# 192 tokens' expert rows fetched instead of 128, 320 dense columns, and the second modulation on TensorE

## Chip, cores and metric

The kernel runs on one core of one Trainium2 chip. The metric is the device time of one execution in microseconds; the times shown are medians of runs. Engines: PE is TensorE's matmul and PEld its weight load, DVE is VectorE, ACT is ScalarE, POOL is GpSimd, SP is SyncE, whose queue starts most transfers. Lnnn is a line of the kernel.

## What is computed

The program is two blocks after each other on 512 tokens of 1024 features. The first (state-space scan, long convolution, output projection) ends in a mixture of 16384 tiny experts, the part that the change touches. The second has two layers of attention and feed-forward with a modulation each.

```python
q = (hb @ wq).reshape(PEER_BLOCK, PEER_HEADS, 2, PEER_DKEY // 2)      # 8 heads, 128 keys a side
s = jnp.einsum('thsd,snd->thsn', q, subkeys)
s1, i1 = lax.top_k(s[:, :, 0], 16);  s2, i2 = lax.top_k(s[:, :, 1], 16)
sc, ci = lax.top_k((s1[..., :, None] + s2[..., None, :]).reshape(128, 8, 256), 16)
idx = e1 * 128 + e2                                                   # 8 x 16 = 128 experts a token
gate = jax.nn.softmax(sc, axis=-1)
act = jax.nn.gelu(jnp.einsum('td,thkd->thk', hb, u_tab[idx])) * gate
out = jnp.einsum('thk,thkd->td', act, v_tab[idx])
# second block, for each layer i: six vectors for the tokens and for the context
sh1, sc1, gt1, sh2, sc2, gt2 = jnp.split(jax.nn.silu(cond) @ w_mod[i] + b_mod[i], 6, axis=-1)
```

## The kernel before

Everything is written out by hand for each engine (tensor_program, vector_program and so on); engines meet through counters, and the order of the code is the order of each engine's queue.

*Two ways through the experts.* For the first 384 tokens (DENSE) the experts are computed densely: all 16384 "up" products U against these tokens, GELU, times a gate that is zero but for 128 experts a token, and then "down" through V. For the last 128 tokens the chosen rows of both tables are fetched instead: 128 gathers from the first table (one row for each of 128 tokens, which lie on the 128 partitions; 512 KB a gather), then 128 from the second. TensorE has no part in these; VectorE reduces each fetched row against the token (L1952) and later adds each row of the second table, scaled, into an accumulator (L1962).

*Precision.* TensorE's operands are split in a rounded part and a remainder ("hi", "lo"), and a product is three matmuls (trio, L271 to L273). A weight tile of 128 x 1024 comes into a ring of six slots (L199, SyncE's queue, Ring.load: in a fixed order; a slot is free when the one who reads it last is done); ScalarE rounds it into one of eight pairs (L240), and POOL (L250, tiles before U17) or VectorE (L261) subtracts.

*Routing (tensor_route, vector_route, ...).* VectorE ranks the keys, ending at about 1063 us, while TensorE already makes U0 to U7 against the dense tokens. Then, for each block tt of 128 tokens, choose(tt) ranks the candidates, which costs VectorE a chain of some 60 instructions (L1641 to L1714); TensorE transposes the result (L1545), and the gates are spread: step u takes four tokens, makes marks o2 (VectorE, L1734) and o1 (dealt among POOL, ScalarE and VectorE by deal(), a planner's table of costs), and four matmuls (L1555) put the gates of four tokens into a bank; ScalarE copies it to a stage (L1811), and eight steps are stored to memory by one 2 MB transfer (SyncE, L3677). There are 96 steps in 12 chunks, NO = 4 buffers of marks. VectorE's generator choose(tt + 1) goes on by one piece a step. choose(3) is that of the gathered tokens; it ends in the row numbers (row16, L1708).

*The expert loop (tensor_experts, ...).* 64 groups gi of two tiles. In a group TensorE makes "up" for U(2gi+2) and U(2gi+3), each 24 matmuls of 384 columns, and "down" for V(2gi), V(2gi+1), each 18 of 512 columns (six banks: three slices of 128 tokens by two halves of the features). U0 to U16 are made beforehand, so the groups to gi = 7 have no "up". For each tile n: ScalarE's GELU (L2026), VectorE's product with the gates (L1941), ScalarE's rounding (L2032), VectorE's remainder (L1943). The gates come back four tiles at a time (Gb, SyncE, L3693).

Between these VectorE takes the rows of chosen_rows(gi), 4 or 5 a group in two bunches, the first table's in groups 0 to 30, the second's in groups 32 to 62. POOL issues a gather (L2080) into one of four buffers (selrow) as soon as the row four before is done; within the program each gather's landing is awaited by VectorE alone.

VectorE also makes the second block's modulation here (mods, L1964 to L1982): for each of 96 tiles of w_mod, which pass through the ring transposed, one or two reductions against the silu of the condition vectors, 160 in all, from group 8 on.

## Time and profile before

| | |
|---|---|
| median of 3 runs | 4271.44 us (4268.54 to 4271.95) |
| the profiled execution | 4277.81 us, its span 4276.0 us |
| TensorE busy | 3972.7 us (93%), weight loads 3173.8 (74%) |
| VectorE busy | 2581.3 us (60%) |
| ScalarE, POOL busy | 1424.2 us (33%), 1699.5 us (40%) |
| transfers | 562.86 MB, mean 132 GB/s |
| mean granted clock of TensorE | 0.965 |

Matmuls overlap, so a matmul's duration says less than the time from one start to the next. "Share" of the transfers is the mean busy share of the core's 16 DMA engines. An engine that is ahead of the others and waits costs nothing; a wait counts where its engine is the one waited for.

### The profile page before, as it was taken

The numbers are of one execution on the slowest core, as the hardware profiler recorded it, in microseconds if no ns is written. First come the engines' busy times: TensorE is split into PE (matmuls) and PEld (weight loads), VectorE is DVE, ScalarE is ACT, GpSimd is POOL, SyncE is SP. The second block draws the span as 40 slices with busy tenths as digits, with TensorE's granted clock in tenths as the row PEclk, the third lists the DMA queues.
The fourth block names the chain that finished last, engine by engine and source line by source line (L and its number), as shares of the span: only waits on it lengthen the run. The fifth ranks groups of instructions, "written<-read, shape, count | busy, mean of one in ns | idle before, by whom it ended". The sixth has DMA issues, their size and how long they took to land.

```text
span 4276.0 us, 50001 instructions
## 1 busy us (share of the span) xinstructions
PE 3972.7 (93%) x19979; PEld 3173.8 (74%) x19979; DVE 2581.3 (60%) x4442; ACT 1424.2 (33%) x2405; POOL 1699.5 (40%) x1029
## 2 busy tenths in 40 slices
PE   7888999999778999999999799889999989889998
PEld 4768755448667888888988666778888868656886
DVE  5687655438995899999887436444434430645334
ACT  4212211113683333333333336532222131533222
POOL 3246433124894444434444320033222354444443
PEclk9998999999889999999999899999999989999999
DMA  7110310142237999989997100012122112002331
GB/s 260 65 35 2 118 47 25 64 159 91 107 143 269 332 326 332 333 319 338 358 330 267 63 20 16 16 45 74 60 64 60 55 50 66 9 26 80 97 94 50
DMA packets 191332, 562.86 MB, mean 132 GB/s; under 512 B 16283, under 2 KB 66651, under 8 KB 188540
## 3 DMA queue, kind: packets, MB, share of 16 engines
q1 hardware_dynamic: 151100, 405.83, 27.1%
q0 software_dynamic: 40000, 153.84, 10.2%
q8 instruction: 158, 2.59, 0.3%
q14 instruction: 74, 0.61, 0.0%
HBM read 530.24 MB, written 29.36 MB: 131 GB/s over the span
## 4 chain that ended last, share of the span: by engine, by line
PE 54%; DVE 16%; issue 4%; POOL 4%; ACT 4%; DMA 1%; DVEq 0%; POOLq 0%; ACTq 0%
PE psum L271 14%; PE psum L273 14%; PE psum L272 14%; PE psum L277 11%; DVE pair L261 4%; DVE selrow L1952 3%; DVE junk L1974 2%; POOL o L1858 1%; PE psum L372 1%; DVE tok L1962 1%; DMA selrow<-peerrow,hiU 1%; DVE Al L1943 1%; ACT Ah L2032 1%; POOL Pe L2811 1%; DVE psum L1941 1%
## 5 line engine op out<-in xcount | busy, mean ns | idle before, releaser
L250 POOL TENSOR_TENSOR pair<-raw_ring,pair 128x1024 fp32r<-128x1024 f32 x263 | 645.5, 2461 | 1266.9 <-ACT pair L240 1214.0
L240 ACT CAST pair<-raw_ring 128x1024 fp32r<-128x1024 f32 x502 | 513.6, 1048 | 403.8 <-PE psum L273 369.0
L271 PE MATMUL psum<-pfh,pair 128*128 128x384 f32 (+1 forms) x1152 | 401.2, 348 | 22.4 <-DVE Al L1943 9.6
L273 PE MATMUL psum<-pfh,pair 128*128 128x384 f32 (+1 forms) x1152 | 396.7, 344 | 0.0
L272 PE MATMUL psum<-pfl,pair 128*128 128x384 f32 (+1 forms) x1152 | 396.3, 344 | 0.0
L271 PE MATMUL psum<-ffh,pair 128*128 128x512 f32 (+1 forms) x1056 | 379.8, 360 | 16.9 <-DVE ffl L2173 16.0
L272 PE MATMUL psum<-ffl,pair 128*128 128x512 f32 (+1 forms) x1056 | 379.3, 359 | 0.0
L273 PE MATMUL psum<-ffh,pair 128*128 128x512 f32 (+1 forms) x1056 | 379.3, 359 | 0.0
L2080 POOL DMA_INDIRECT selrow<-peerv,hiU x128 | 238.2, 1861 | 295.0 <-DVE tok L1962 255.5
L2080 POOL DMA_INDIRECT selrow<-peerrow,hiU x128 | 217.0, 1695 | 288.7 <-DVE hiF L1952 263.8
L271 PE MATMUL psum<-pair,Ah 128*128 128x512 f32 x768 | 305.5, 398 | 9.3 <-DVE pair L261 7.6
L261 DVE TENSOR_TENSOR pair<-raw_ring,pair 128x1024 fp32r<-128x1024 f32 x239 | 282.6, 1218 | 47.9 <-ACT pair L240 47.9
L272 PE MATMUL psum<-pair,Ah 128*128 128x512 f32 x768 | 305.4, 398 | 0.0
L273 PE MATMUL psum<-pair,Al 128*128 128x512 f32 x768 | 305.2, 397 | 0.0
L271 PEld LDWEIGHTS psum<-pfh,pair 128*128 128x128 f32 x1152 | 218.2, 189 | 39.1 <-DVE Al L1943 19.1
L271 PEld LDWEIGHTS psum<-ffh,pair 128*128 128x128 f32 x1056 | 199.9, 189 | 50.2 <-issue 16.4
L2440 DVE SCALAR_TENSOR_TENSOR X<-psum,mods,X 128x512 f32<-128x512 f32 (+1 forms) x264 | 170.1, 660 | 107.7 <-PE psum L273 107.7
L272 PEld LDWEIGHTS psum<-ffl,pair 128*128 128x128 f32 x1056 | 201.5, 191 | 32.1
L272 PEld LDWEIGHTS psum<-pfl,pair 128*128 128x128 f32 x1152 | 218.4, 190 | 7.5
L273 PEld LDWEIGHTS psum<-ffh,pair 128*128 128x128 f32 x1056 | 199.8, 189 | 31.9
L273 PEld LDWEIGHTS psum<-pfh,pair 128*128 128x128 f32 x1152 | 218.3, 189 | 5.2
L2588 DVE TENSOR_REDUCE st<-psum 128x1 f32<-128x768 f32 (+4 forms) x160 | 124.5, 807 | 150.9 <-PE psum L277 149.0
(644 smaller groups left out, 9068.7 us busy)
## 6 DMA issues: line engine op xcount, KB each, us to landing
raw_ring<-wmod SPq DMA_DIRECT2D x144, 512.0 KB
raw_ring<-peeru SPq DMA_DIRECT2D x128, 512.0 KB
raw_ring<-peerv SPq DMA_DIRECT2D x128, 512.0 KB
raw_ring<-win SPq DMA_DIRECT2D x48, 512.0 KB
gates<-stage SPq DMA_DIRECT2D x12, 2048.0 KB, 7.2
Gb<-gates SPq DMA_DIRECT2D x32, 768.0 KB, 9.3
raw_ring<-wgate SPq DMA_DIRECT2D x44, 512.0 KB
raw_ring<-wup SPq DMA_DIRECT2D x44, 512.0 KB
```

The source lines that it names most:

```text
L240: ac.e.copy(self.pair(t)[0], k.R.of(t)).then_inc(*k.A.up("hi", t))
L250: po.e.tensor_tensor(lo, k.R.of(t), hi.bitcast(F), ALU.subtract).then_inc(*k.G.up("lo", t))
L261: dv.e.tensor_tensor(lo, k.R.of(t), hi.bitcast(F), ALU.subtract).then_inc(*k.V.up("lo", t))
L271: e.matmul(out, w[0], x[0], start=first, stop=False, skip_group_check=True)
L272: e.matmul(out, w[0], x[1], start=False, stop=False, skip_group_check=True)
L273: return e.matmul(out, w[1], x[0], start=False, stop=last, skip_group_check=True)
L277: return e.matmul(out, w, x, start=first, stop=last, skip_group_check=True)
L1952: e.tensor_tensor_reduce(x, x, k.htok, 1.0, 0.0, ALU.mult, ALU.add, k.act1[:, s:s + 1]).then_inc(*V.up("row", s))
L1974: e.tensor_tensor_reduce(k.junk, w, k.cb2[1], 1.0, 0.0, ALU.mult, ALU.add, mod[:, j, 1:2]).then_inc(*V.up())
L2080: e.indirect_dma_start(out=k.sel_rows[s % 4], out_offset=None, in_=table, in_offset=at).then_inc(*k.rowl[s % 4].up())
L2440: e.scalar_tensor_tensor(out=x, in0=B.of((key, "down", gi, q, s))[:, 0:b - a], scalar=m[:, 40 + q, s:s + 1], in1=x, op0=ALU.mult, op1=ALU. ...
L2588: dv.e.tensor_reduce(s[:, 0:1], k.B.of((at.key, "s", i, w))[:, 0:at.units[i].n], AX, ALU.max, negate=True).then_inc(*k.V.up(at.key, "m", i ...
```

## The change

- Dense tokens 320 instead of 384 (DENSE); the gates of 320 tokens are spread: 80 steps, 10 chunks.
- Rows are fetched for 192 tokens: ROWS_OF = 192 gathers from each table. The first 64 of each (MIXED) serve tokens 320 to 383: 64 tokens lie on the partitions twice, and each half of the partitions takes 64 of the token's 128 experts. Their row numbers, gates and values have tensors of their own (row16b, gateb, act1b, act2b), the tokens' features are transposed a second time onto both halves (htok2), and the two halves of the second accumulator (acc2) are added at the end by a matmul with a doubled identity (sel64).
- A group takes 6 or 7 rows, in bunches of 3 and 3 or 4. The four buffers and POOL's rule stay.
- choose(2) also makes row16b. The last block has only 16 steps, and VectorE does two pieces of choose(3) in every other one.
- The second modulation leaves VectorE and the expert loop. TensorE makes it in the routing: a tile (w_mod untransposed now) is eight matmuls with 32 columns of weights, which go to four groups of 32 partitions; ScalarE copies four tiles' sums (copied), TensorE adds the four groups and transposes by sel4 (turned), ScalarE copies the result. The first LEAD = 20 tiles come before choose(0), the other 76 one a step, beside the spreading. The ring's order and SyncE's loads follow. The spreading has four banks instead of six, "mod2" two.
- deal() counts 0.2 more a step for ScalarE.

The diff, cut to its core:

```diff
-DENSE, CHUNKS, SPREADS = 384, 12, 96
+DENSE, CHUNKS, SPREADS = 320, 10, 80
+MIXED, ROWS_OF, LEAD = 64, 192, 20
...
+    for hf in range(2):
+        bank = B.take(("ht2", hf), 1, SIX)
+        pe.wait_ge(B.free(("ht2", hf)))
+        for q in range(4):
+            o = slice(128 * q, 128 * q + 128)
+            for c in range(2):
+                mm(e, bank[64 * c:64 * c + 64, o], k.pfh[4 * hf + q][:, DENSE:384].bitcast(F), k.sq["ident"], True, False)
+            for c in range(2):
+                i = mm(e, bank[64 * c:64 * c + 64, o], k.pfl[4 * hf + q][:, DENSE:384].bitcast(F), k.sq["ident"], False, True)
+        i.then_inc(*P.up("ht2", hf))
...
+    def modulated(t):
+
+        if t % 4 == 0:
+            B.take(("mod2", t // 4), 1, PAIR)
+            pe.wait_ge(B.free(("mod2", t // 4)), A.at("cond2"))
+        o = slice(128 * (t % 4), 128 * (t % 4) + 128)
+        w = k.R.of(("wmod2", t))
+        pe.wait_ge(k.R.at(("wmod2", t)))
+        for q in range(8):
+            r = slice(32 * (q % 4), 32 * (q % 4) + 32)
+            i = mm(e, B.of(("mod2", t // 4))[r, o], k.cond2[:, q, :], w[:, 128 * q:128 * q + 128], q < 4, q > 3)
+        i.then_inc(*P.up("mod2", t))
+        k.R.over(("wmod2", t), P.now())
+
+    def turned(g):
+        pe.wait_ge(A.at("mrow2", g), G.at("sel64"))
+        for c in range(4):
+            i = mm(e, B.of(("mod2", g))[:, 2 * c:2 * c + 2], k.mrow2[g % 2][:, 128 * c:128 * c + 128], k.sel4)
+        i.then_inc(*P.up("modT2", g))
+
+    for t in range(LEAD):
+        if t > 7 and t % 4 == 0:
+            turned(t // 4 - 2)
+        modulated(t)
+    turned(LEAD // 4 - 2)
+    turned(LEAD // 4 - 1)
     choose(0)
     for u in range(SPREADS):
         tt, n = u // 32, u % NO
-        bank = B.take(("sp", u), 1, SIX)
+        bank = B.take(("sp", u), 1, FOUR)
         pe.wait_ge(B.free(("sp", u)), V.at("o2", u))
         for i2 in range(4):
             o = slice(128 * i2, 128 * i2 + 128)
@@ -1557,7 +1598,12 @@
         if u % 32 == 24 and tt < 2:
             choose(tt + 1)
         if u in BESIDE:
-            project_in(k, pe, ("U", BESIDE[u]), k.ux, SEGU, None, SIX)
+            project_in(k, pe, ("U", BESIDE[u]), k.ux, SEGU, None, FOUR)
+        if u + LEAD < 96:
+            modulated(u + LEAD)
+        g = (u + LEAD - 6) // 4
+        if u % 4 == 2 and LEAD // 4 <= g < 24:
+            turned(g)
...
-        load["scalar"] += 0.58
+        load["scalar"] += 0.58 + 0.2
...
-        if tt == 3:
+        if tt > 1:
             dv.wait_ge(V.now())
             e.scalar_tensor_tensor(out=place, in0=k.esel[:, 0:128], scalar=128.0, in1=k.esel[:, 128:256], op0=ALU.mult, op1=ALU.add).then_inc(*V.up())
             dv.wait_ge(V.now())
+        if tt == 3:
             e.tensor_copy(k.row16, place).then_inc(*V.up("rows"))
+        if tt == 2:
+            for c in range(4):
+                e.tensor_copy(k.act1b[32 * c:32 * c + 32, :], place[64 + 32 * (c % 2):96 + 32 * (c % 2), 64 * (c // 2):64 * (c // 2) + 64]).then_inc(*V.up())
+            dv.wait_ge(V.now())
+            e.tensor_copy(k.row16b, k.act1b).then_inc(*V.up("rows2"))
...
-        next(nxt, None)
+        for _ in range(2 if tt == 2 and u % 2 == 0 else 1):
+            next(nxt, None)
...
+    def copied(g):
+        ac.wait_ge(P.at("mod2", 4 * g + 3), P.at("modT2", g - 2) if g > 1 else None)
+        e.copy(k.mrow2[g % 2], B.of(("mod2", g))).then_inc(*A.up("mrow2", g))
+
+    def turned(g):
+        i, j = g // 12, 4 * (g % 12)
+        ac.wait_ge(P.at("modT2", g))
+        e.copy(k.mods2[i][:, j:j + 4, :], v3(B.of(("mod2", g))[:, 0:8], 2)).then_inc(*A.up("modT2", g))
+        B.over(("mod2", g), A.now())
+
+    copied(0)
+    for g in range(1, LEAD // 4):
+        copied(g)
+        turned(g - 1)
+    turned(LEAD // 4 - 1)
...
+        g = (u + LEAD - 5) // 4
+        if u % 4 == 1 and LEAD // 4 <= g < 24:
+            copied(g)
+        g = (u + LEAD - 7) // 4
+        if u % 4 == 3 and LEAD // 4 <= g < 24:
+            turned(g)
...
-            ts, hs = slice(128 * tt, 128 * tt + 128), slice(512 * hf, 512 * hf + 512)
-            i = trio(e, B.of(("dense", tt, hf)), (k.Ah[n % 4][:, ts], k.Al[n % 4][:, ts]), (hi[:, hs], lo[:, hs]), n == 0, n == 127)
+            ts, hs = slice(128 * tt, min(128 * tt + 128, DENSE)), slice(512 * hf, 512 * hf + 512)
+            i = trio(e, B.of(("dense", tt, hf))[0:ts.stop - ts.start, :], (k.Ah[n % 4][:, ts], k.Al[n % 4][:, ts]), (hi[:, hs], lo[:, hs]), n == 0, n == 127)
...
-        for tt in range(4):
-            i = turn_in(k, e, bank[:, 128 * tt:128 * tt + 128], k.tok[:, tt, 128 * j:128 * j + 128])
-        i.then_inc(*P.up("tok", j))
+        o = slice(128 * j, 128 * j + 128)
+        for tt in (0, 1, 3):
+            turn_in(k, e, bank[:, 128 * tt:128 * tt + 128], k.tok[tt][:, o])
+        turn_in(k, e, bank[:, 256:DENSE], k.tok[2][0:DENSE - 256, o])
+        mm(e, bank[:, DENSE:384], k.acc2[:, o], k.sel64).then_inc(*P.up("tok", j))
...
+    for i in range(2):
+        e.tensor_tensor(k.mods2[i], k.mods2[i], bc(k.vec["bmod2"][:, 48 * i:48 * i + 48], 2, [128, 48, 2]), ALU.add).then_inc(*V.up("mods2", i))
...
-        x = k.sel_rows[s % 4]
+        x, c = k.sel_rows[s % 4], s % ROWS_OF
+        mixed = c < MIXED
+        c -= 0 if mixed else MIXED
         dv.wait_ge(k.rowl[s % 4].at(s // 4 + 1))
-        if s < 128:
-            dv.wait_ge(A.at("htok", 1))
-            e.tensor_tensor_reduce(x, x, k.htok, 1.0, 0.0, ALU.mult, ALU.add, k.act1[:, s:s + 1]).then_inc(*V.up("row", s))
+        if s < ROWS_OF:
+            dv.wait_ge(A.at("htok2", 1))
+            act1 = k.act1b if mixed else k.act1
+            e.tensor_tensor_reduce(x, x, k.htok2 if mixed else k.htok, 1.0, 0.0, ALU.mult, ALU.add, act1[:, c:c + 1]).then_inc(*V.up("row", s))
             return
-        a = k.act2[:, s - 128:s - 127]
-        if s == 128:
+        if s == ROWS_OF:
             dv.wait_ge(A.at("gelu", "rows"))
+            e.tensor_tensor(k.act2b, k.act2b, k.gateb, ALU.mult).then_inc(*V.up())
             e.tensor_tensor(k.act2, k.act2, k.gate, ALU.mult).then_inc(*V.up())
             dv.wait_ge(V.now())
-            e.tensor_scalar(k.acc, x, a, None, ALU.mult).then_inc(*V.up("row", s))
+        a, acc = (k.act2b if mixed else k.act2)[:, c:c + 1], k.acc2 if mixed else k.acc
+        if c == 0:
+            e.tensor_scalar(acc, x, a, None, ALU.mult).then_inc(*V.up("row", s))
             return
         dv.wait_ge(V.at("row", s - 1))
-        e.scalar_tensor_tensor(out=k.acc, in0=x, scalar=a, in1=k.acc, op0=ALU.mult, op1=ALU.add).then_inc(*V.up("row", s))
-
-    def mods(t):
-
-        i, j = (0, t) if t < 49 else (1, t - 49)
-        mod = k.mods2[i]
-        b2 = k.vec["bmod2"][:, 48 * i:48 * i + 48]
-        both = 48 if i == 0 else 16
-        if j < 48:
-            w = R.of(("wmod2", i, j))
-            dv.wait_ge(R.at(("wmod2", i, j)), A.at("crow2", 1))
-            if j < both:
-                e.tensor_tensor_reduce(k.junk, w, k.cb2[1], 1.0, 0.0, ALU.mult, ALU.add, mod[:, j, 1:2]).then_inc(*V.up())
-                dv.wait_ge(V.now())
-            e.tensor_tensor_reduce(w, w, k.cb2[0], 1.0, 0.0, ALU.mult, ALU.add, mod[:, j, 0:1]).then_inc(*V.up())
-            R.over(("wmod2", i, j), V.now())
-            return
-        dv.wait_ge(V.now())
-        for s in range(2):
-            n = 48 if s == 0 else both
-            e.tensor_tensor(mod[:, 0:n, s], mod[:, 0:n, s], b2[:, 0:n], ALU.add).then_inc(*V.up())
+        e.scalar_tensor_tensor(out=acc, in0=x, scalar=a, in1=acc, op0=ALU.mult, op1=ALU.add).then_inc(*V.up("row", s))
...
-            if 0 <= t - MODS < 98:
-                mods(t - MODS)
             if t + 2 < 128:
                 up(t + 2)
-            for s in rows[2 * i:2 * i + 2] if i == 0 else rows[2:]:
+            for s in rows[0:len(rows) // 2] if i == 0 else rows[len(rows) // 2:]:
...
-    for gi in range(NG):
-        rows = [s for s in chosen_rows(gi + 1) + (chosen_rows(gi + 2) if gi + 1 == GROUPS else [])] if gi != GROUPS else []
-        rows = iter(rows)
-        for n in ups(gi):
-            W.lo(po, ("U", n))
-        for s in rows if gi < 8 else ():
-            row(s)
-        for n in (2 * gi, 2 * gi + 1):
-            for s in range(2):
-                nxt = next(rows, None)
-                if nxt is not None:
-                    row(nxt)
-            W.lo(po, ("V", n))
-        for s in rows:
-            row(s)
+    for s in range(4, 2 * ROWS_OF):
+        row(s)
+    for n in range(128):
+        W.lo(po, ("V", n))
...
+    for t in range(96):
+        if t - LEAD in BESIDE:
+            use(("U", BESIDE[t - LEAD]))
+        raw(("wmod2", t), d["wmod2"][t])
+    for n in range(FIRST + len(BESIDE), AHEAD):
...
-    R.load(sp, ("U", FIRST + 7))
     for ch in range(CHUNKS):
+        R.load(sp, ("wmod2", min(8 * ch + LEAD + 10, 95)))
         sp.wait_ge(A.at("sp", 8 * ch + 7))
         e.dma_start(gd[ch], k.stage[ch % 2]).then_inc(*k.stl[ch % 2].up())
-        if ch == 0:
-            R.load(sp, ("U", AHEAD - 1))
-        if ch == 9:
-            R.load(sp, ("V", 1))
```

Two places show how the instructions of an engine stand now. First VectorE in the expert loop, a little over half a group in its first half. ISA with selrow is a fetched row (a second ISA line reads the sum out), with junk or raw_ring the modulation; pair is a weight tile's remainder, psum<-psum,Gb the product, Al its remainder. Before:

```order
L1952 ISA selrow_1024_261,hiF_128_230<-selrow_1024_261,htok_1024_259 128x1024
L1952 ISA hiF_128_230 128x1
L261 TENSOR_TENSOR pair_2048_60<-raw_ring_6144_59,pair_2048_60 128x1024
L261 TENSOR_TENSOR pair_2048_62<-raw_ring_6144_59,pair_2048_62 128x1024
L261 TENSOR_TENSOR pair_2048_61<-raw_ring_6144_59,pair_2048_61 128x1024
L1974 ISA junk_1024_282,mods_96_53<-raw_ring_6144_59,crow_1024_281 128x1024
L1974 ISA mods_96_53 128x1
L1976 ISA raw_ring_6144_59,mods_96_53<-raw_ring_6144_59,crow_1024_280 128x1024
L1976 ISA mods_96_53 128x1
L1941 TENSOR_TENSOR psum<-psum,Gb_1536_278 128x384
L1943 TENSOR_TENSOR Al_384_268<-psum,Ah_384_264 128x384
L1952 ISA selrow_1024_262,hiF_128_230<-selrow_1024_262,htok_1024_259 128x1024
```

and now:

```order
L2049 ISA selrow_1024_270,hiF_128_230<-selrow_1024_270,htok_1024_261 128x1024
L2049 ISA hiF_128_230 128x1
L2049 ISA selrow_1024_271,hiF_128_230<-selrow_1024_271,htok_1024_261 128x1024
L2049 ISA hiF_128_230 128x1
L2049 ISA selrow_1024_268,hiF_128_230<-selrow_1024_268,htok_1024_261 128x1024
L2049 ISA hiF_128_230 128x1
L261 TENSOR_TENSOR pair_2048_60<-raw_ring_6144_59,pair_2048_60 128x1024
L261 TENSOR_TENSOR pair_2048_62<-raw_ring_6144_59,pair_2048_62 128x1024
L261 TENSOR_TENSOR pair_2048_61<-raw_ring_6144_59,pair_2048_61 128x1024
L2035 TENSOR_TENSOR psum<-psum,Gb_1280_286 128x320
L2037 TENSOR_TENSOR Al_320_276<-psum,Ah_320_272 128x320
L2049 ISA selrow_1024_269,hiF_128_230<-selrow_1024_269,htok_1024_261 128x1024
```

The modulation's reductions are gone, and three rows stand in a bunch where two stood.

Second, TensorE ahead of the first choice, in the routing. squares is the identity, esel and gate the choice, o the marks, cond the condition vectors, mrow and idx ScalarE's copies. Before:

```order
L277 MATMUL psum<-squares_1920_49,pfl_512_196 128x128
L372 MATMUL psum<-squares_1920_49,esel_256_232 128x128 x2
L372 MATMUL psum<-squares_1920_49,gate_128_233 128x128
L277 MATMUL psum<-o_17360_512_235,o_19408_512_239 128x128 x4
L277 MATMUL psum<-o_17872_512_236,o_19920_512_240 128x128 x4
```

and now:

```order
L277 MATMUL psum<-raw_ring_6144_59,cond_31464_256_249 32x128 x64
L277 MATMUL psum<-sel_15392_2_267,mrow_31720_512_250 128x2 x4
L277 MATMUL psum<-raw_ring_6144_59,cond_31464_256_249 32x128 x32
L277 MATMUL psum<-sel_15392_2_267,idx_1024_223 128x2 x4
L277 MATMUL psum<-raw_ring_6144_59,cond_31464_256_249 32x128 x32
L277 MATMUL psum<-sel_15392_2_267,mrow_31720_512_250 128x2 x4
L277 MATMUL psum<-raw_ring_6144_59,cond_31464_256_249 32x128 x32
L277 MATMUL psum<-sel_15392_2_267,idx_1024_223 128x2 x4
L277 MATMUL psum<-sel_15392_2_267,mrow_31720_512_250 128x2 x4
L372 MATMUL psum<-squares_1920_49,esel_256_232 128x128 x2
L372 MATMUL psum<-squares_1920_49,gate_128_233 128x128
L277 MATMUL psum<-o_17376_512_235,o_19424_512_239 128x128 x4
```

Twenty tiles of the modulation (160 matmuls) and their five transposing sums stand before the choice; in the diff above, another stands behind each spread.

## Rows read from the trace of the kernel before

**Rows 1.** The page: share of the transfer engines' time in tenths, 40 slices of 106.9 us

```profile
DMA  7110310142237999989997100012122112002331
```

**Rows 2.** Stretches: length, PE, PEld, DVE, ACT, POOL busy us; clock, DMA share, GB/s

```profile
1098.00:1286.00 188.00, 141.00 (x836) 123.18 (x837) 171.74 (x464) 156.87 (x362) 186.09 (x200) 0.84 0.33 132
1322.00:1406.00 84.00, 74.58 (x304) 58.65 (x303) 66.73 (x103) 27.05 (x36) 40.91 (x28) 0.94 0.79 281
1413.00:1836.00 423.00, 415.02 (x2054) 369.26 (x2053) 391.89 (x592) 138.10 (x201) 176.21 (x98) 1.00 0.93 331
...
2000.00:2100.00 100.00, 100.00 (x504) 90.25 (x503) 89.21 (x101) 36.56 (x51) 50.61 (x27) 1.00 0.97 364
```

**Rows 3.** TensorE in order of time: start, duration, line, operation; expert loop, first feed-forward

```profile
2050.77 0.34 PE L271 MATMUL psum<-pfh,pair 128*128 128x384 f32 x1
...
2055.97 0.39 PE L271 MATMUL psum<-pair,Ah 128*128 128x512 f32 x1
...
2062.03 0.40 PE L273 MATMUL psum<-pair,Al 128*128 128x512 f32 x1
...
3002.46 0.28 PE L271 MATMUL psum<-ffh,pair 128*128 128x256 f32 x1
...
3005.17 0.28 PE L273 MATMUL psum<-ffh,pair 128*128 128x256 f32 x1
```

**Rows 4.** VectorE in order of time, a group of the first half, rows of the second

```profile
1587.85 0.56 DVE L1941 TENSOR_TENSOR psum<-psum,Gb 128x384 f32<-128x384 f32 x1
...
1589.43 1.22 DVE L1952 CUSTOM_DVE_ANT_0 selrow<-selrow,htok 128x1024 f32<-128x1024 f32 x1
...
1591.71 3.49 DVE L261 TENSOR_TENSOR pair<-raw_ring,pair 128x1024 fp32r<-128x1024 f32 x3
...
1604.95 0.56 DVE L1941 TENSOR_TENSOR psum<-psum,Gb 128x384 f32<-128x384 f32 x1
...
1905.74 2.66 DVE L1962 SCALAR_TENSOR_TENSOR tok<-selrow,best,tok 128x1024 f32<-128x1024 f32 x2
```

**Rows 5.** All instructions of line 1941 (the product): min/median/max ns, first and last start

```profile
L1941 DVE TENSOR_TENSOR psum<-psum,Gb x111: 556/560/567, 1413.2 to 2340.9; 128x384 f32<-128x384 f32 x111
L1941 DVE TENSOR_TENSOR pr<-gl,Gb x17: 549/552/554, 1321.3 to 1406.1; 128x384 f32<-128x384 f32 x17
```

**Rows 6.** Transfer queues, 1413 to 2341 us: packets, MB, share of 16 engines

```profile
q1 hardware_dynamic: 86064, 186.86, 53.9%
q0 software_dynamic: 32175, 117.12, 36.7%
```

**Rows 7.** Gathers of the early groups: POOL's issues, VectorE's waits, chain of waits

```profile
1354.28 1.31 POOL L2080 DMA_INDIRECT selrow<-peerrow,hiU  x1 [0.30 <-issue]
...
1363.36 1.23 DVE L1952 CUSTOM_DVE_ANT_0 selrow<-selrow,htok 128x1024 f32<-128x1024 f32 x1 [1.27 <-DMA selrow<-peerrow,hiU]
...
1332.91 1.68 POOL selrow L2080
...
1334.90 10.36 DMA selrow<-peerrow,hiU
```

**Rows 8.** What line 1952 (first half's rows) waited for: us, times

```profile
  DMA selrow<-peerrow,hiU: 7.4, 9
```

**Rows 9.** Around the first choice: the end of VectorE's ranking, then TensorE

```profile
1059.97 2.81 DVE fidx L1631
...
1086.42 0.39 PE L277 MATMUL psum<-squares,pfl 128*128 128x128 f32 x2
1096.51 0.66 PE L372 MATMUL psum<-squares,esel 128*128 128x128 f32 x2 [9.70 <-DVE gate L1714]
```

**Rows 10.** SyncE's stores of the gates, all twelve

```profile
DMA to landing us min/median/max: 6.3/7.2/8.4
```

**Rows 11.** TensorE: two outputs on halves of the array, and one output at a time

```profile
38.82 5.32 PE L277 MATMUL psum<-raw_ring,vecs 128*2 128x512 f32 x24
...
799.79 3.60 PE L277 MATMUL psum<-zT,raw_ring 128*128 128x512 f32 x8
```

104 lines of the change are left out of this document (59 added, 45 removed).

## The prediction

> **What bounds the kernel now.** I read the slices of the page first, then a table of stretches, then the instructions of the expert loop, then the transfer queues. The slices [rows 1] show that the DMA engines are nine tenths busy in one long stretch only, the expert loop (slices 14 to 21). The table [rows 2] splits the part of the program that changes: the spreading of the gates (1098 to 1286 us), the eight groups of the expert loop whose "up" products were made beforehand (1322 to 1406), and the rest of the loop, of which the first half and 100 us of the second are shown. In the loop TensorE (0.98 to 1.00 busy), VectorE (0.89 to 0.93) and the transfers (0.93 to 0.97, 364 GB/s at best) are each near their limit at once, and this decides the case: what is taken from one is a gain only as far as the other two leave room.
>
> *TensorE.* From the first row to the second 30 matmuls of 384 columns start, 0.173 us apart; to the third, 26 of 512 columns, 0.233 us; from the fourth to the fifth 23 of 256 columns, 0.118 us [rows 3]. So time goes by moving columns, with no floor down to 256. A group has 48 of the first and 36 of the second: 8.3 + 8.4 = 16.7 us.
>
> *VectorE.* One group of the first half takes 17.10 us from product to product of the same parity [rows 4]. The products of tiles 17 to 127 start from 1413.2 to 2340.9 us, 110 tiles or 55 groups, 16.87 us a group on average. The 17 before stand from 1321.3 to 1406.1; the first three are made at once, the 14 after them take about 80 us, 11.5 us a group [rows 5].
>
> *Transfers.* Over 928 us the ring's queue moved 186.86 MB in 53.9% of the engines' time, thus 374 GB/s while at work, and the gathers 117.12 MB in 36.7%, 344 GB/s [rows 6]. A ring tile of 0.524 MB costs 1.40 us of all engines, a gather 1.52 us.
>
> **The expert loop, where the change acts most.** "Up" matmuls fall from 384 to 320 columns: 48 x 64 columns x 0.45 ns = 1.4 us less per group, 15.3 us instead of 16.7. The third slice of "down" has 64 rows now, but its moving side stays at 512 columns, so it costs what it did.
>
> VectorE loses the modulation, two to four reductions a group, and gains rows: 384 gathers over 62 groups, 6.2 a group, where 256 gave 4.1. A group is then 4 subtractions of 1.15 us (three in 3.49), two products with rounding and remainder (1.58 us from the product to the next row, 1.35 at 320 of 384 columns) and 6.2 rows of 1.14 us in the first half (two in 2.28), of 1.3 in the second (two in 2.66) [rows 4]: 4.6 + 2.7 + 7.1 = 14.4 us, and 15.4 us.
>
> The transfers of a group are now 6.2 gathers (9.4 us), 4 tiles (5.6 us) and 0.33 MB of gates (0.9 us): 15.9 us. Before they were 4.1 gathers, 6 tiles and 0.39 MB, 15.7 us. The bytes that the modulation took away, the rows bring back.
>
> Then the order. VectorE takes its rows in bunches of three where they were twos, from four buffers as before. POOL can issue a gather only when the row that held its buffer is done, and issues follow each other at 2.0 us, as from 1332.91 to 1334.90 [rows 7]. In a bunch that starts at 0, the buffers are free at 1.1, 2.3 and 3.4 us, and the issues stand at about 1.5, 3.5 and 5.5. The second of a run, issued at 1354.28, let VectorE start its row at 1363.36 after a wait, 9.1 us later; the fourth of a run landed 10.4 us after its issue [rows 7]. In the short half of a group the next bunch starts 5.9 us after the last one (3.4 of rows, 1.15, 1.35), and its third row, which is that second gather, is wanted at 8.2 us: it may take 4.7 us. In the long half it may take 7.0 us. So VectorE will wait for gathers, where it now waits 7.4 us in all [rows 8]. The bound from below is the transfers' work, 15.9 us, with nothing lost between; the bound from above is 9.1 us each time, 4.4 + 2.1 us on top of 14.4, which is 20.9 us. Between them I take **17.0 us**, nearer the low end, since in 2000 to 2100 us the engines ran at 0.97 with nobody waiting [rows 2], and since the ring's bursts that delay a gather are shorter without modulation tiles. 55 groups x (17.0 - 16.87) = **+7 us**. That TensorE now asks for only 15.3 us is worth nothing then: its time off is spent waiting for products.
>
> The early groups have no "up" matmuls to hide in: VectorE 2 subtractions, two products and 6.2 rows, 12.1 us; transfers 13.1 us. Here a bunch must follow within 4.8 us. They go from 11.5 to 13.1 at least; I take 15.3, with 7 such groups **+27 us** (+11 to +45).
>
> At the loop's end the second accumulator is spread by eight small matmuls: **+1 us**.
>
> **Before the loop.** Today TensorE is idle from 1086.8 to 1096.5 us, waiting for VectorE's first choice [rows 9], and the spreading starts at 1098 [rows 2]. The change puts 20 modulation tiles between. The "up" products end 5 us earlier, the 64 tokens' second transposes take 4, so the tiles start at about 1086 with six loaded; 14 more arrive at 1.40 us each, 20 us, plus 2 of a transfer's delay, and ScalarE takes the gate's exponential only after the last of its copies. The first choice is then made at about 1112 instead of 1096.5: **+15 us** (bounds +2, if all tiles were there, and +25).
>
> Spreading: 80 steps instead of 96. The first 64 run at the present 188 / 96 = 1.96 us, 125 us. The last 16 carry a whole choice, 34 us of VectorE (1062.8 to 1096.5 for the first one [rows 9]), and 16 x 0.9 us of their own (188 less three choices, by 96), 49 us: 174 in place of 188. The transfers are light here today, a share of 0.33 [rows 2]; the tiles add 76 x 1.40 = 106 us and bring it to about 0.95. A chunk's 2 MB store lands after 7.2 us [rows 10], the next tile is asked for right behind it, and TensorE has only two in hand, so waits of 3 to 4 us come in at nine places, mostly covered by the four buffers of marks. I give that 6 us: 188 - 174 - 6 = **-8 us** (-20 to +15). TensorE's own part is small if the four 32-row outputs overlap: on two halves of the array 24 records of 512 columns took 5.32 us, where 8 without overlap took 3.60 [rows 11]. A tile is 16 records of 128 columns: at 0.11 us each 1.8 us with no overlap, 0.5 with all.
>
> The page TensorEngine Tiling (Array Packing) of the Trainium skill, section Key Properties, says that a change of tiling mode drains TensorE, which would speak against tiles put between spreads; no row here shows a price, and the sum has none for it.
>
> The last six "up" products before the loop are 0.67 us shorter, and five of them stand in line: **-3 us**.
>
> Sum: +15 - 8 - 3 + 27 + 7 + 1 = **+39 us** on the profiled execution's 4277.8 us (its span is 4276.0), 4317; the median of the runs lies 6.4 us under it at 4271.4, so I expect 4310.
>
> **The rivals.**
> *The gathers keep up.* The loop then runs at its transfer floor, 16.0 us a group and 13.2 early: 55 x -0.87 = -48, early +12, the other terms +5: -31, **4240 us**. For it: with pairs VectorE hardly ever waited [rows 8]. Against it: it asks for 0.99 of the DMA engines' time, beside 0.97 in the best 100 us. By the page DMA: Bandwidth & Descriptors of the Trainium skill (section Anatomy of one DMA, 2.0 us + bytes / 436 GB/s) a gather takes 3.2 us, under the 4.7 us allowed, and this rival would be the likely one. The trace differs, with its 9.1 us.
> *Three gathers against four buffers bound the loop.* If the second gather takes 7.7 us as a rule, a group loses 3.0 us in the short half and 0.7 in the long one and takes 18.1 us, and the early ones 18: 55 x 1.2 = +66, +45 and the other +5 make +116, **4387 us**. It decides from a mean landing of about 7 us on. For it: 9.1 and 10.4 us [rows 7], at a share of only 0.79. Against it: with less of modulation in the ring, a gather has less to stand behind.
> *The spreading is held by its tiles.* If TensorE gets each tile late, it keeps 188 us in spite of 16 steps less, or runs to 205; with the later start that is +30 on the forecast, **4340 us**.
> *The change doesn't shorten "up"*, because 320 columns cost as much as 384: the rows at 256 columns exclude it.
>
> **How the numbers follow.** My forecast 0.38, gathers keep up 0.29, buffers bound 0.23, spreading held 0.10. About 0.2%, 8.5 us, is what a measurement can tell here. Of the forecast's own range, 4275 to 4345, nearly all is slower; the first rival is nearly all faster. So faster 0.30, same 0.10, slower 0.60. The range takes in the first rival and most of the second's price: 4230 to 4400.
>
> **What would show it.** Right: VectorE's rows wait for the gathers in sum well over 100 us; TensorE waits for VectorE's products and its busy share in the loop falls under 0.97; a DMA share of 0.93 or more; a product period near 17.0 us; the first spread at about 1113. Wrong: a period under 16.3 with few such waits (first rival), or over 17.6 with a DMA share under 0.9 (second). If the spreading is over 185 us long with TensorE waiting for ring tiles, the third.

## The result and the profile after

The changed kernel takes 4349.26 us (median of 4 runs, 4339.06 to 4358.32) against 4269.99 us (4 runs, 4267.96 to 4271.95) for the kernel before: a ratio of 1.0182, 95% interval 1.0165 to 1.0198, or 79 us slower. The forecast was 4310 us with a range of 4230 to 4400. The profiled execution is the fastest of the four, 4339.06 us with a span of 4337.3; the account below is of this one against the profiled execution before, +61.3 us.

The page's slices answer to [rows 1]. The eleventh and twelfth, 2 and 3 tenths before, are 7 and 8 now, with the modulation's tiles beside the spreading, and the full stretch ends a slice later.

```profile
DMA  6110310242787999999999400011112111002221
```

Stretches answer to [rows 2] (length, busy us of PE, PEld, DVE, ACT, POOL with their instructions, granted clock, share of the transfers, GB/s): the last tiles ahead of the first choice in two parts, the early groups, the rest of the expert loop.

```profile
1087.00:1100.00 13.00, 11.47 (x160) 8.55 (x160) 4.86 (x3) 1.50 (x4) 0.00 (x0) 0.59 1.03 413
1100.00:1112.00 12.00, 8.73 (x107) 7.69 (x107) 0.78 (x3) 3.26 (x7) 0.00 (x0) 0.64 0.99 369
...
1359.00:1477.00 118.00, 86.16 (x327) 62.56 (x326) 89.84 (x145) 25.55 (x37) 65.66 (x45) 0.84 0.83 293
...
1477.00:2409.00 932.00, 870.18 (x4625) 732.02 (x4624) 754.77 (x922) 291.81 (x441) 487.30 (x334) 0.99 0.92 331
```

The bounds of the stages come from all instructions of one line: the marks (L1790, of before L1734), ScalarE's copies to the stage (L1871, before L1811), the products, which answer to [rows 5]. Min/median/max ns, then first and last start. First the kernel before:

```profile
L1734 DVE TENSOR_TENSOR o<-squares,psum x96: 660/676/690, 1098.3 to 1281.9; 128x512 f32<-128x512 f32 x96
...
L1811 ACT COPY stage<-psum x96: 559/565/587, 1101.6 to 1288.0; 128x512 f32<-128x512 f32 x96
```

and the changed one:

```profile
L1790 DVE TENSOR_TENSOR o<-squares,psum x80: 666/680/689, 1113.3 to 1323.3; 128x512 f32<-128x512 f32 x80
...
L1871 ACT COPY stage<-psum x80: 561/565/593, 1116.5 to 1327.4; 128x512 f32<-128x512 f32 x80
...
L2035 DVE TENSOR_TENSOR psum<-psum,Gb x111: 486/494/497, 1477.4 to 2409.3; 128x320 f32<-128x320 f32 x111
L2035 DVE TENSOR_TENSOR pr<-gl,Gb x17: 479/486/490, 1359.3 to 1470.3; 128x320 f32<-128x320 f32 x17
```

From first mark to the end of the last copy (its start and 0.6 us) is the spreading; then a gap to the first product; then the early stretch, up to the 18th product; then the loop, up to the last product; then the rest of the program.

| stage, us | before | forecast | after |
|---|---|---|---|
| first mark stands at | 1098.3 | +15 | 1113.3 (+15.0) |
| spreading | 190.2 | -8 | 214.7 (+24.5) |
| gap to the first product | 32.8 | -3 | 31.4 (-1.4) |
| early stretch | 91.9 | +27 | 118.1 (+26.2) |
| loop (a group) | 927.7 (16.87) | +7 (17.0) | 931.9 (16.94), +4.2 |
| behind the last product | 1935.1 | +1 | 1928.0 (-7.1) |
| sum | | +39 | +61.3 |

One stage is off by more than all others together: the spreading, by 32 us. The chart of waits of the changed kernel, 1113 to 1325 us (who waited for whom: us in total, times, longest):

```profile
DVE o L1790 <- PE psum L277: 45.0, 28, 5.9
...
PE psum L277 <- DMA raw_ring<-wmod: 27.0, 7, 5.2
...
PEld psum L277 <- issue: 13.8, 63, 0.4
```

and of its expert loop, 1420 to 2409 us. Before, VectorE waited for gathers only the 7.4 us of [rows 8], all of it ahead of 1420 us, and the weight load 17.6 us for VectorE's remainders (Al) from 1420 to 2341 us. Now:

```profile
PEld psum L271 <- DVE Al L2037: 65.3, 41, 5.2
...
DVE selrow L2049 <- DMA selrow<-peerrow,hiU: 59.4, 31, 4.1
...
DVE acc L2061 <- DMA selrow<-peerv,hiU: 35.9, 33, 3.4
...
DVE selrow L2049 <- DMA selrow<-peerrow,row16b: 14.1, 12, 2.6
...
DVE acc L2061 <- DMA selrow<-peerv,row16b: 11.4, 12, 2.0
```

VectorE waits for gathers 121 us there (131 with the early groups), TensorE's weight load 65 us for VectorE's remainders and its matmuls 54 us. POOL's issues in one group, in order of time, show where the delay begins (start, duration, in brackets the idle time ahead and its end):

```profile
1620.90 1.44 POOL L2157 DMA_INDIRECT selrow<-peerrow,hiU  x1 [0.90 <-DVE hiF L2049]
1626.87 1.42 POOL L2157 DMA_INDIRECT selrow<-peerrow,hiU  x1 [4.52 <-DVE hiF L2049]
1628.60 1.99 POOL L2157 DMA_INDIRECT selrow<-peerrow,hiU  x1 [0.30 <-issue]
1630.89 0.94 POOL L2157 DMA_INDIRECT selrow<-peerrow,hiU  x1 [0.31 <-issue]
```

with VectorE's rows of the same group:

```profile
1625.12 1.22 DVE L2049 CUSTOM_DVE_ANT_0 selrow<-selrow,htok 128x1024 f32<-128x1024 f32 x1
1626.26 1.22 DVE L2049 CUSTOM_DVE_ANT_0 selrow<-selrow,htok 128x1024 f32<-128x1024 f32 x1
...
1631.08 1.22 DVE L2049 CUSTOM_DVE_ANT_0 selrow<-selrow,htok 128x1024 f32<-128x1024 f32 x1
1632.29 1.23 DVE L2049 CUSTOM_DVE_ANT_0 selrow<-selrow,htok 128x1024 f32<-128x1024 f32 x1
1634.88 1.23 DVE L2049 CUSTOM_DVE_ANT_0 selrow<-selrow,htok 128x1024 f32<-128x1024 f32 x1 [1.36 <-DMA selrow<-peerrow,hiU]
```

POOL issues nothing for 4.5 us, until VectorE gives back the first buffer of a bunch at 1626.3 (the row that started at 1625.12); the second issue of the run, at 1628.6, is the one that VectorE waits for at 1634.9, 6.3 us later.

### The profile page after: what moved, and what is told of

Read it like the earlier page. It is cut to its first block, busy times and chain, and to the rows that moved or that the text cites. A ratio compares the mean times of both kernels' runs of the same rounds, so it can differ in the third digit from the quotient of the medians.

```text
span 4337.3 us, 53351 instructions
## 1 busy us (share of the span) xinstructions
PE 3972.3 (92%) x21659; PEld 3126.4 (72%) x21659; DVE 2510.3 (58%) x4309; ACT 1384.3 (32%) x2366; POOL 1770.1 (41%) x1128
## 4 chain that ended last, share of the span: by engine, by line
PE 48%; DMA 11%; DVE 11%; POOL 5%; issue 5%; ACT 4%; SPq 0%; DVEq 0%; POOLq 0%; ACTq 0%
PE psum L277 13%; PE psum L271 11%; PE psum L272 11%; PE psum L273 11%; DVE pair L261 4%; DMA selrow<-peerv,hiU 3%; DMA selrow<-peerrow,hiU 3%; POOL selrow L2157 2%; DMA raw_ring<-wmod 1%; DMA selrow<-peerrow,row16b 1%; DVE acc L2061 1%; DMA selrow<-peerv,row16b 1%; DVE selrow L2049 1%; PE psum L372 1%; POOL Pe L2877 1%
## 5 line engine op out<-in xcount | busy, mean ns | idle before, releaser
L271 PE MATMUL psum<-pfh,pair 128*128 128x320 f32 (+1 forms) x1152 | 378.8, 329 | 61.6 <-DVE Al L2037 48.7
L273 PE MATMUL psum<-pfh,pair 128*128 128x320 f32 (+1 forms) x1152 | 372.0, 323 | 0.0
L272 PE MATMUL psum<-pfl,pair 128*128 128x320 f32 (+1 forms) x1152 | 372.0, 323 | 0.0
L271 PE MATMUL psum<-pair,Ah 128*128 128x512 f32 (+1 forms) x768 | 310.2, 404 | 42.8 <-DVE pair L261 36.1
L273 PE MATMUL psum<-pair,Al 128*128 128x512 f32 (+1 forms) x768 | 307.8, 401 | 0.0
L272 PE MATMUL psum<-pair,Ah 128*128 128x512 f32 (+1 forms) x768 | 307.6, 400 | 0.0
L2157 POOL DMA_INDIRECT selrow<-peerv,hiU x128 | 185.9, 1453 | 169.3 <-DVE acc L2061 148.7
L2157 POOL DMA_INDIRECT selrow<-peerrow,hiU x128 | 184.7, 1443 | 171.9 <-DVE hiF L2049 150.3
L2111 ACT CAST Ah<-psum 128x320 fp32r<-128x320 f32 x111 | 47.4, 427 | 631.0 <-DVE psum L2035 631.0
L271 PEld LDWEIGHTS psum<-ffh,pair 128*128 128x128 f32 x1056 | 201.4, 191 | 55.4 <-issue 16.2
```

What stands on the lines that cost most here:

```text
L271: e.matmul(out, w[0], x[0], start=first, stop=False, skip_group_check=True)
L272: e.matmul(out, w[0], x[1], start=False, stop=False, skip_group_check=True)
L273: return e.matmul(out, w[1], x[0], start=False, stop=last, skip_group_check=True)
L2111: e.copy(k.Ah[n % 4], products(k, n)).then_inc(*A.up("Ah", n))
L2157: e.indirect_dma_start(out=k.sel_rows[s % 4], out_offset=None, in_=table, in_offset=at).then_inc(*k.rowl[s % 4].up())
```

## The experiments

Two questions: does the loop lose to the four buffers, to the transfers' rate or to TensorE; and what of the spreading is transfers, what TensorE, what VectorE's choice. Stages of all runs, from the lines of marks, copies and products in each trace (us):

| run | median | first mark | spreading | gap | early | loop, a group | behind |
|---|---|---|---|---|---|---|---|
| before | 4270 | 1098.3 | 190.2 | 32.8 | 91.9 | 16.87 | 1935.1 |
| changed | 4349 | 1113.3 | 214.7 | 31.4 | 118.1 | 16.94 | 1928.0 |
| e1_no_tiles | 4301 | 1113.8 | 171.3 | 31.2 | 121.6 | 17.01 | 1927.7 |
| e2_no_loads | 4328 | 1119.5 | 194.3 | 31.4 | 120.0 | 16.98 | 1927.4 |
| e3_ahead | 4333 | 1119.9 | 198.0 | 31.3 | 119.9 | 16.98 | 1927.4 |
| e4_twos | 4330 | 1118.4 | 207.5 | 31.7 | 118.3 | 16.97 | 1926.7 |
| e5_six_buffers | 4244 | 1115.6 | 215.0 | 31.4 | 107.5 | 15.36 | 1928.3 |
| e6_up_256 | 4348 | 1114.4 | 214.9 | 31.4 | 120.8 | 17.04 | 1929.0 |
| e7_rows_alone | 4433 | 1097.9 | 170.2 | 31.3 | 122.2 | 19.58 | 1933.1 |
| e8_modulation_alone | 4330 | 1118.3 | 242.3 | 33.6 | 90.6 | 16.63 | 1928.0 |
| e9_single_rows | 4282 | 1121.3 | 215.0 | 31.4 | 120.0 | 15.78 | 1930.3 |
| e10_five_buffers | 4264 | 1119.8 | 215.0 | 31.4 | 112.6 | 15.56 | 1927.6 |
| e11_six_ahead_twos | 4229 | 1115.1 | 200.6 | 31.6 | 108.2 | 15.34 | 1927.6 |
| e12_early_choice | 4218 | 1091.9 | 200.8 | 31.0 | 109.1 | 15.36 | 1928.1 |

The kernel before took 4269.6 to 4271.0 us (medians) beside these. The first mark moves by up to 8 us between kernels that are the same up to there: the first modulation tile starts at 1082.9 us in the changed kernel's trace, at 1089.1 in that of e3. In all traces with the modulation on TensorE it starts between 1078.0 and 1090.6 us. That scatter comes from ahead of the changed part, and the changed kernel's own four runs spread over 19 us. Of each trace the stages are to be compared, not where they stand. They repeat well: in the five traces with the same code for the spreading (changed, e5, e6, e9, e10) it takes 214.7 to 215.0 us, and where the code of the loop and the early groups is the same (changed, e1 to e4) a group takes 16.94 to 17.01 us and the early stretch 118.1 to 121.6.

### The spreading

*e1_no_tiles.* 76 tiles neither loaded nor multiplied. Their transposing sums, ScalarE's copies of them and the 0.2 that deal() counts for these are left out with them.

```diff
-        if u + LEAD < 96:
-            modulated(u + LEAD)
-        g = (u + LEAD - 6) // 4
-        if u % 4 == 2 and LEAD // 4 <= g < 24:
-            turned(g)
...
-        raw(("wmod2", t), d["wmod2"][t])
+        if t < LEAD:
+            raw(("wmod2", t), d["wmod2"][t])
```

> The changed kernel without the 76 modulation tiles beside the spreading: neither loaded nor multiplied (that part of the modulation is left out; the 20 tiles ahead of the first choice stay). In the changed kernel the spreading takes 214 us from the first marks to the last copy, where 190 stood before. Theory (the tiles are the price: TensorE waits 27 us for them and each costs it about 0.66 us): the spreading falls to about 172 us and the time by about 40, to 4300 to 4310 us. Rival (VectorE's choice of the last 16 steps, two pieces in every other one, and fewer steps for it hold the spreading): it stays above 200 us, and the time falls by less than 12 us.

Measured: 4300.81 us (4298.71 to 4303.47), ratio to before 1.0067 (1.0050 to 1.0084); spreading 171.3 us. The theory holds: the tiles cost 43 us of the spreading. Without them it is within 3 us of the 174 us of my working, and both parts are borne out: 123.0 us for the first 64 steps (125 in the working) and 48.5 for the last 16 (49).

*e2_no_loads.* The tiles' matmuls stay, on a tensor that lies in memory.

```diff
-        w = k.R.of(("wmod2", t))
-        pe.wait_ge(k.R.at(("wmod2", t)))
+        w = k.R.of(("wmod2", t)) if t < LEAD else k.htok
+        pe.wait_ge(k.R.at(("wmod2", t)) if t < LEAD else A.at("htok", 1))
```

> The changed kernel with the 76 tiles' matmuls beside the spreading kept, but made from a tensor that lies in memory, so without their transfers (the modulation's values are then not those of the reference). Theory (transfers late behind SyncE's 2 MB stores are over half of the loss): TensorE's waits of 27 us go, the spreading takes 185 to 190 us instead of 214, the time falls by 24 to 30 us. Rival (TensorE's own work for the tiles is the loss): the spreading stays at 205 or more, the time falls by under 10 us.

Measured: 4327.82 us (4326.08 to 4328.71); spreading 194.3 us. So of the 43 us about 20 are the tiles' lateness, and 23, or 0.30 us a tile, stay with the matmuls, the transposing sums and ScalarE's copies, which e1 left out together. That these 23 are TensorE's is likely and wasn't tested by itself: from e1 to e2 TensorE's busy time in the spreading grows from 122 to 172 us, ScalarE's only from 134 to 135, and VectorE's marks wait 25.5 us for TensorE instead of 4.7. It lies between the two answers: I had expected the waits to be over half, 185 to 190 us, and the rival put all on TensorE.

*e3_ahead.* SyncE asks for more before it turns to the store.

```diff
-        R.load(sp, ("wmod2", min(8 * ch + LEAD + 10, 95)))
+        R.load(sp, ("wmod2", min(8 * ch + LEAD + 13, 95)))
         sp.wait_ge(A.at("sp", 8 * ch + 7))
```

> The changed kernel with SyncE asking for three tiles more before each store of the gates (to tile 8 ch + 33 instead of 8 ch + 30). Theory (the store of 2 MB keeps the next tile back, and TensorE has too few in hand): TensorE's waits for ring tiles in the spreading fall from 27 us to under 10, the spreading to about 197 us, the time by 12 to 20 us. Rival (the transfers' rate bounds the spreading, not their order): waits and time stay within 5 us.

Measured: 4333.05 us (4322.84 to 4335.08), ratio 1.0138; spreading 198.0 us, 16.7 less, in the forecast range. TensorE's waits for ring tiles have all but gone, 1.2 us instead of 27.0:

```profile
PE psum L277 <- DMA raw_ring<-wmod: 1.2, 2, 1.0
```

So the order in which SyncE asks was the cause, not the rate of the transfers: the same bytes went in less time. Two things keep the next tile back in that order, and e3 goes round both at once. Ahead of each store SyncE waits until ScalarE has made the last copy of the chunk, and asks for nothing meanwhile; then the 2 MB stand ahead of the tile. In the changed kernel, 1113 to 1325 us:

```profile
SPq L3745 <- ACT stage L1871: 64.8, 9, 8.7
```

At the third of the stores SyncE had last asked for a tile at about 1170; the store went out at 1178.27 and the next tile was asked for at 1178.94, and the matmul that wanted it started at 1187.35. How much is SyncE's wait and how much the 2 MB wasn't separated.

The wait for that tile, in TensorE's order of time, shows what stands behind it (o are the marks, 8 records a spread; raw_ring,cond is a tile of 16 records):

```profile
1182.50 1.14 PE L277 MATMUL psum<-o,o 128*128 128x128 f32 x8
1187.35 1.08 PE L277 MATMUL psum<-raw_ring,cond 128*32 128x128 f32 x16 [3.71 <-DMA raw_ring<-wmod]
1188.36 2.08 PE L277 MATMUL psum<-o,o 128*128 128x128 f32 x8
1190.37 1.08 PE L277 MATMUL psum<-raw_ring,cond 128*32 128x128 f32 x16
1191.38 1.33 PE L277 MATMUL psum<-o,o 128*128 128x128 f32 x8
1192.64 0.64 PE L277 MATMUL psum<-raw_ring,cond 128*32 128x128 f32 x16
```

Behind the stall a spread takes 2.08 us and a tile 1.08 instead of 1.14 and 0.64: the granted clock from 1187.4 to 1191.4 us is 0.50, the lower of the engine's two levels (1.2 GHz), and 1.00 (2.4 GHz) from 1192.6 on. Behind the six other waits, of 3.0 to 5.2 us, the granted clock of the next 4 us was 0.50 to 0.66. It was low in the 25 us ahead of the first choice too, 0.59 and 0.64 in the stretches above. So one wait can cost more than its length. Their sum costs less: e2 and e3 take away 27.0 and 25.8 us of waits, and the spreading gets 20.4 and 16.7 us shorter.

*e4_twos.* Two tiles behind every second spread.

```diff
-        if u + LEAD < 96:
-            modulated(u + LEAD)
+        for t in (u + LEAD - 1, u + LEAD) if u % 2 else ():
+            if t < 96:
+                modulated(t)
```

> The changed kernel with two tiles of the modulation behind every second spread instead of one behind each. The profile shows TensorE's weight load 0.20 us idle for no shown reason at each return from a tile to a spread, 63 times. Theory (a change of the array's tiling costs 0.20 us): half of the returns go, 7 us of the spreading if TensorE holds it, so 4 to 8 us of the time. Rival (the 0.20 us is hidden, or it is a wait of another kind): no change, or up to 5 us slower because two tiles are wanted at once.

Measured: 4330.30 us (4327.38 to 4338.03), ratio 1.0135 (1.0118 to 1.0152). The spreading is 7.2 us shorter (207.5), as expected, and the weight load's idle time of that kind has fallen from 13.8 us in 63 places by 9.4 us:

```profile
PEld psum L277 <- issue: 4.4, 18, 0.4
```

The forecast was 4 to 8 us of the time. The median fell by more, 19 us, but this kernel's profiled execution is its slowest and the changed one's the fastest, and they differ by 1 us; I take the 7 us of the stage as shown and leave the rest open. The page TensorEngine Tiling (Array Packing) of the Trainium skill, section Key Properties, says that a change of the tiling mode drains TensorE; the trace agrees with it, in 13.8 us of idle time of the weight load in 63 places, 0.2 us each, at the returns from the 32-column tiles, and in e4 the idle time went with the returns. That the drain and nothing else fills the 0.2 us no run shows.

### The loop

*e5_six_buffers.* Two more buffers, in memory that the routing leaves free (the fifth gather therefore waits for VectorE's product of tile 3, and act2 moves); everything else the same.

```diff
-        x, c = k.sel_rows[s % 4], s % ROWS_OF
+        x, c = k.sel_rows[s % NS], s % ROWS_OF
...
-        po.wait_ge(V.at("row", s - 4) if s > 3 else None, V.at("rows2" if c < MIXED else "rows"))
+        po.wait_ge(V.at("row", s - NS) if s >= NS else V.at("act", 3) if s == 4 else None, V.at("rows2" if c < MIXED else "rows"))
```

> The changed kernel with six buffers for the fetched rows instead of four; the rest as it is. In the changed kernel the first 16 products after the three made at once take 15.4 us a group, the loop behind them 16.94 us, and VectorE waits 131 us in sum for gathers. Theory (the gathers' delay after their issue, against four buffers, costs part of the loop): the waits fall by more than half, the early groups to 13.5 to 14.5 us a group, the loop to 16.3 to 16.7, and the time by 15 to 45 us. Rival (the engines of the transfers are full, so buffers only move the wait): early groups over 15, loop over 16.85, time within 6 us of 4349. Second rival (TensorE or ScalarE bounds the loop): waits fall and the period stays.

Measured: 4244.28 us (4241.05 to 4249.68), ratio to before 0.9942, interval 0.9923 to 0.9960: 105 us less than the changed kernel, over twice the most I had expected, and faster than the kernel before. Its loop, as a stretch and by its products:

```profile
1470.00:2315.00 845.00, 843.94 (x4592) 720.83 (x4593) 753.29 (x921) 303.23 (x442) 514.39 (x333) 1.00 0.98 365
```

```profile
L2042 DVE TENSOR_TENSOR psum<-psum,Gb x111: 485/492/500, 1469.4 to 2314.4; 128x320 f32<-128x320 f32 x111
```

Its queues in that stretch, which answer to [rows 6]:

```profile
q0 software_dynamic: 48107, 175.17, 55.4%
q1 hardware_dynamic: 65464, 132.74, 42.1%
```

15.36 us a group: that is TensorE's 15.3 us from the widths of its matmuls, and it is busy all the time. VectorE's waits for gathers are 11 us in all. What each gather takes has not become shorter. From issue to landing, min/median/max, first in the changed kernel and then with six buffers:

```profile
DMA to landing us min/median/max: 4.8/7.2/11.6
```

```profile
DMA to landing us min/median/max: 5.1/8.3/13.0
```

A gather lands later than with four buffers (8.3 us in place of 7.2), and the kernel is faster, since more of them are under way ahead of their use.

*e10_five_buffers.* One more buffer instead of two.

> The changed kernel with five buffers for the fetched rows, between its four (16.94 us a group, 4349 us) and the six of an earlier run (15.36 us, 4244 us). Theory (a wait that each further buffer shortens until TensorE's 15.3 us bound the loop): most of the gain comes with the fifth, loop 15.6 to 16.0 us, time 4265 to 4290 us. Rival (only six let both bunches of a group be under way at once): loop over 16.4, time over 4315 us.

Measured: 4263.83 us (4257.48 to 4268.87, 10 runs), ratio to before 0.9982 (0.9972 to 0.9991), loop 15.56 us. Nearly all of the loop's gain, 1.38 of 1.58 us a group, comes with the fifth buffer; the early groups gain 5.5 us with it and 5.1 with the sixth. Both came out a little better than I expected (15.6 to 16.0 us a group, 4265 to 4290 us).

*e9_single_rows.* Four buffers, the rows spread over the group.

```diff
+            for s in rows[3 * i:3 * i + 1]:
+                row(s)
             if t + 2 < 128:
                 up(t + 2)
-            for s in rows[0:len(rows) // 2] if i == 0 else rows[len(rows) // 2:]:
+            for s in rows[1:3] if i == 0 else rows[4:5]:
                 row(s)
         for n in (2 * gi, 2 * gi + 1):
             k.W.vector_lo(dv, ("V", n))
+            for s in rows[5:6] if n % 2 == 0 else rows[6:]:
+                row(s)
```

> The changed kernel with its four buffers, but VectorE's rows in six places of a group (one or two at a time, between its other operations) instead of two bunches of three or four. With six buffers the loop fell from 16.94 to 15.36 us a group. Theory (it is the bunch against the number of buffers that costs: buffers come free together and the gathers land together): with the rows spread VectorE's waits for gathers fall from 121 us (1420 us on) to under 60, the loop to 15.7 to 16.3 us a group, the time by 35 to 70 us. Rival (the number of gathers under way alone sets the rate, wherever the rows stand; four in flight at 7 us each): loop within 0.15 us of 16.94.

Measured: 4281.74 us (4267.12 to 4287.93, 9 runs), ratio 1.0013 (0.9999 to 1.0026), loop 15.78 us, 68 us less than the changed kernel. With four buffers and nothing but another order 1.16 of the 1.58 us a group are won. So most of it is the bunch against the buffers: three or four rows taken in a run give their buffers back together, POOL has nothing to issue in between, and the gathers then come in a run too. Waits for gathers are still 76 us (131 in the changed kernel), 69 of them from 1420 us on, where I had expected under 60, and the early groups, which have no "up" matmuls to hide in, gain nothing.

*e6_up_256.* TensorE gets 1.4 us less a group.

```diff
-            project_in(k, pe, ("U", n), k.ux, SEGU, None, (6, 7))
+            project_in(k, pe, ("U", n), lambda q, s: (k.pfh[q][:, 0:256], k.pfl[q][:, 0:256]), [(0, 256)], None, (6, 7))
```

> The changed kernel with 256 instead of 320 columns in the loop's "up" matmuls (64 dense tokens' products are left out, so the output isn't the reference's): 1.4 us less for TensorE in each group, everything else the same. Theory (since the change TensorE is not what the loop waits for): the loop stays at 16.94 us a group, plus or minus 0.1, and the time within 8 us. Rival (TensorE is still part of the chain, with its matmuls in line with VectorE's products): the period falls by 0.4 us or more, the time by over 20.

Measured: 4348.02 us (4343.66 to 4355.24), loop 17.04 us. As expected, if at the edge of it (16.94 plus or minus 0.1): with 1.4 us less work a group TensorE wins nothing. In the changed kernel TensorE isn't what the loop waits for.

*e7_rows_alone* and *e8_modulation_alone* are the two halves of the change. In e7 the modulation is back on VectorE, with the code of the kernel before (mods, its tiles in the loop's part of the ring, the transposed w_mod, six banks for the spreading); in e8 DENSE is 384, ROWS_OF 128, and the mixed rows' code is gone.

> The rows' part of the change alone: 320 dense columns, 384 gathers in bunches of three from four buffers, but the second modulation on VectorE in the loop, as before. Theory (VectorE gets 14.4 to 15.4 us a group for rows and tiles and another 3 us for the modulation where it runs, and the transfers 18.7 us): start of the spreading back at 1098 us, spreading 165 to 172 us, early groups as in the changed kernel, loop 19 us or more in the groups with modulation (8 to 56), about 18.7 on the mean, time 4385 to 4420 us. Rival (the loop is bound by something else than VectorE and transfers): loop near 17, time 4270 or less.

> The modulation's part of the change alone: 384 dense columns, 256 gathers in pairs as before, but the second modulation by TensorE ahead of and beside the spreading. Theory (TensorE bounds the old loop, so VectorE's and the transfers' relief is worth little, and the routing pays): start of the spreading at about 1113 us, spreading 215 to 235 us instead of 190, early groups 11.5 us, loop 16.7 to 16.8 instead of 16.87, time 4295 to 4315 us. Rival (the transfers and VectorE hold the old loop): loop 16.3 or less, time under 4285.

Measured: rows alone 4432.51 us (4427.26 to 4435.35), ratio 1.0378; modulation alone 4329.50 us (4327.55 to 4333.76), ratio 1.0142. Rows alone cost 163 us, 149 of them in the loop (19.58 us a group, where I expected 18.7 on the mean), and the time is above the 4385 to 4420 us that I expected. Modulation alone costs 60 us: it gives the loop 13 us (16.63 us a group, TensorE's 16.7) and takes 20 at the start and 52 in the spreading. I had expected 4295 to 4315 us and a spreading of 215 to 235; it took 242.3. Together they cost 79, not 223: in the loop the rows fill the room that the modulation leaves. The move of the modulation is needed for the rows and pays nothing by itself. The loop of e8 runs at TensorE's pace with the transfers at 0.79:

```profile
1420.00:2300.00 880.00, 872.71 (x4321) 784.03 (x4320) 623.18 (x772) 307.46 (x418) 349.10 (x222) 1.00 0.79 281
```

### A version that beats both

*e11_six_ahead_twos* has the edits of e3, e4 and e5 together.

> Three earlier edits together on the changed kernel: six buffers, SyncE asking for three tiles more ahead of each store, two modulation tiles behind every second spread. If their gains add, 4349 - 105 - 16 - 19 = 4209 us; but the last two both shorten the same waits in the spreading (TensorE's own work there is about 190 us), so I expect spreading 190 to 196 us, early groups 107, loop 15.4 us a group, and 4218 to 4230 us. Rival (a shorter spreading is given back by a later first product): time 4238 to 4244.

*e12_early_choice* goes on from there:

```diff
-MIXED, ROWS_OF, LEAD = 64, 192, 20
+MIXED, ROWS_OF, LEAD = 64, 192, 16
...
     for t in range(LEAD):
+        if t == 12:
+            choose(0)
         if t > 7 and t % 4 == 0:
             turned(t // 4 - 2)
         modulated(t)
...
     for g in range(1, LEAD // 4):
         copied(g)
         turned(g - 1)
+        if g == 1:
+            choose(0)
     turned(LEAD // 4 - 1)
-    choose(0)
...
-        R.load(sp, ("wmod2", min(8 * ch + LEAD + 13, 95)))
+        R.load(sp, ("wmod2", min(8 * ch + LEAD + 13, 95)) if ch < 9 else ("U", 15))
```

> The kernel of the run before with the first choice put behind 12 tiles of the modulation instead of 20 on TensorE, and ScalarE's exponential for it behind the second copied group, 16 tiles ahead of the spreading instead of 20, 80 beside it; and SyncE asks for the first weight tiles of the expert loop ahead of the last store. Theory (VectorE waits 19 us for that exponential, and the choice gates the spreading): first marks at about 1103 us instead of 1113 to 1119, spreading 192 to 200 us, gap to the first product 25 us instead of 31, together 8 to 20 us less than that run. Rival (TensorE's work ahead of and in the spreading is one sum that only moves): under 5 us less.

Measured: e11 4228.77 us (4222.29 to 4234.15), ratio to before 0.9897 (0.9877 to 0.9918); e12 4218.37 us (4207.71 to 4225.42), ratio 0.9879 (0.9860 to 0.9898), 131 us less than the changed kernel and 53 less than the one before. e11 came out in its range; its spreading, 200.6 us where I expected 190 to 196, is no better than e3's alone, so the pairs of tiles add nothing once the tiles are in time. In e12 the way from the first tile to the first mark fell from 30.4 us (1082.9 to 1113.3 in the changed kernel) to 13.9 (1078.0 to 1091.9):

```profile
1078.01 2.83 PE L277 MATMUL psum<-raw_ring,cond 128*32 128x128 f32 x96
...
1090.04 0.69 PE L372 MATMUL psum<-squares,esel 128*128 128x128 f32 x2
```

The choice follows 12 tiles, and TensorE doesn't wait for it (for the tiles themselves it waits 2.3 us). In the changed kernel VectorE stood 18.6 us for ScalarE's exponential:

```profile
1110.49 0.29 DVE L1762 TENSOR_REDUCE mx<-gate 128x8 f32<-128x128 f32 x1 [18.56 <-ACT gate L1852]
```

The first mark stands at 1091.9 us, well ahead of the 1103 expected, and the spreading takes 200.8 us (192 to 200 expected). The first mark alone overstates the gain, since four tiles now stand between it and the first spread. From the first tile to the last copy it is 231.4 us in e11 and 214.7 in e12, 16.7 less. The medians differ by 10.4 us, within the 8 to 20 expected, but the four runs of each overlap, and e12's profiled execution is its fastest. The gap to the first product was to fall to 25 us and stayed at 31.0. POOL, in order of time, shows why (idle time ahead in brackets; the first names the matmul that came last by the profile, while the code waits there for the last store as well, which went out at 1292.74 and landed 7.2 us later at the least):

```profile
1300.87 1.07 POOL L2170 DMA_INDIRECT selrow<-peerrow,row16b  x1 [14.80 <-PE psum L273]
...
1304.76 0.94 POOL L2170 DMA_INDIRECT selrow<-peerrow,row16b  x1 [0.31 <-issue]
1305.72 6.98 POOL L250 TENSOR_TENSOR pair<-raw_ring,pair 128x1024 fp32r<-128x1024 f32 x3
```

The weight tiles were there, but POOL subtracts them only behind its first four gathers, which wait for the last store to land (in the changed kernel the idle time there is put down to that store, 15.8 us). TensorE stood 4.1 us for POOL at 1308. Subtracting first would be the next edit; it was not tried.

## Why the prediction was right and where it failed

*The start, +15.* Measured +15.0. The order of events was right: 20 tiles from 1082.9 to 1108.6, the transfers full (share 0.99 to 1.03), ScalarE's exponential behind its last copy, then 2.85 us of waiting for the gate. Two things keep this from being a proof. I had put the length down to the transfers alone; but TensorE waits only 2.5 us for tiles there and is busy 22.6 of 25.8 us at a granted clock of 0.67, and no run says which of the two would hold it without the other. And that it is 15.0 to the tenth is luck: from the first tile to the first mark it takes 29.4 to 32.8 us in the eleven traces that have 20 tiles there (30.4 in the changed kernel's), but where it begins moves, and the first mark stands at 1113.3 to 1121.3 us, at the median 1118.3, or +20. The profiled execution is the earliest.

*The spreading, -8.* This step failed, measured +24.5. Of its parts, 174 us without the tiles was right (171.3). What I gave the tiles was wrong: "waits of 3 to 4 us come in at nine places, mostly covered by the four buffers of marks. I give that 6 us". They came at seven places, up to 5.2 us, 27.0 us in all, and added 20 us (e2): the buffers of marks covered a quarter of them, not most. That VectorE's marks wait for TensorE too (45.0 us, 25.5 in e2), and the low clock behind the waits, fit this; what each adds wasn't separated. And TensorE's part, "small if the four 32-row outputs overlap", was left out of the sum though I had bounded it by 0.5 and 1.8 us a tile: a tile takes 0.64 us and 0.20 for the return, and 0.30 us each, 23 us in all, reached the spreading's length (with the transposing sums and copies in it, see e2). The rival that named this ("held by its tiles", to which I gave 0.10) came true beside the forecast, and beyond its 205 us; its price of +30 didn't follow from its own numbers, since 188 to 205 us in place of the forecast's 180 is +8 to +25, and the later start was in the forecast already.

*The early groups, +27.* Measured +26.2. Both parts of the working are there, in other sizes: it had +11 for VectorE's and the transfers' longer work and +16 for gathers against buffers. Six buffers take 10.6 us back, and 15.6 stay. VectorE's waits for gathers in this stretch grew from 6.2 to 18.2 us. That the sum agrees so closely is partly luck.

*The loop, +7.* Measured +4.2; 16.94 us a group for 17.0 us, which was a choice between bounds of 15.9 and 20.9. VectorE waits 131 us for gathers (said: well over 100), the share is 0.92 (said: 0.93 or more), TensorE's waits are there and its busy share is 0.93 (said: under 0.97), and it has slack (e6). But the reason I gave for the size was half wrong, and the close agreement is luck. I took 17.0 as near the transfers' floor of 15.9 us, as if the transfers were nearly full. The floor isn't there: with six buffers a group takes 15.36 us at a share of 0.98, thus 15.0 us of transfers, and TensorE is the bound. What was mis-sized is the gather: I took 344 GB/s from [rows 6], and 175.17 MB in 55.4% of 845 us are 374 GB/s, so 6.1 gathers a group cost 8.5 us, not 9.4. By the same working they went at 340 in e8, 360 in the changed kernel and 375 in e9, so the rate isn't a constant of a gather, and a floor worked out from it wasn't one. Why they went at 344 before isn't known. So the term was right, and the split of blame was not: all of 16.94 - 15.36 = 1.58 us goes with six buffers in place of four, and 1.16 of it with the order alone (e9). The rival "three gathers against four buffers bound the loop" (0.23) named the right cause at too high a price (18.1 us), since the landing takes 7.2 us at the median, and it had been reckoned with 7.7 for the second of a run; its own rule, that it decides from a mean of about 7 us on, was off with it. The rival "gathers keep up" was excluded at four buffers. At six (e5) its mechanism holds, with waits of 11 us in all, but that e5 took 4244 us where the rival gave 4240 is chance: the loop is 83 us shorter than before, not 48, and the spreading 25 us longer, not 8 shorter.

*Behind the loop, +1.* Measured -7.1. All runs with the modulation on TensorE show 1926.7 to 1930.3 us there, the two with it on VectorE 1935.1 and 1933.1. The difference builds up in the second block. What makes it wasn't tested and stays open.

*The sum.* +39 forecast, +61 in the profiled execution, +79 in the medians. The 22 us missing in the profiled one are +32 of the spreading, -8 behind the loop and -2 of the rest. The other 18 us are the choice of executions: the profiled one of the kernel before is 8 us above its median, that of the changed kernel, its fastest, 10 below. The changed kernel's four runs scatter by 19 us. The kernel before's four lie within 4 us, but the 18 taken beside the last experiments within 17; e5 and e9 scatter by 9 and 21 us. The 10 us would fit the other traces with the same code, where the first mark stands up to 8 us later, the early stretch is up to 3.5 us longer and the loop up to 4; which of them made it isn't known.

## What to carry to other kernels

Count buffers against the bunch in which they are consumed, not against the mean rate: with four buffers in bunches of three a loop lost 1.58 us of 16.94 to waits, although the transfers had 8% to spare, and a fifth buffer or a more even order took back most of it. Before such a loss is put down to bandwidth, ask what the share is in the stretch and add one buffer. And work that is moved "beside" another stage is paid in that stage's scarcest engine: let a queue ask for enough loads before it waits for a large store's data and sends it. Here three tiles more took 16.7 us off the spreading.

## What the runs showed of the hardware

- A gather of 512 KB takes 7.2 us at the median from issue to landing with four buffers and 8.3 with six, at shares of 0.92 and 0.98. The page DMA: Bandwidth & Descriptors of the Trainium skill (section Anatomy of one DMA) would give it 3.2 us, an estimate from the page's 2.0 us + bytes / 436 GB/s; the fastest here took 4.8. The measured number decides how many buffers are needed.
- The transfer engines held 365 GB/s at a share of 0.98 over 845 us, and 413 GB/s over 13 us with ring tiles alone.
- Behind a wait of 3.7 us TensorE's matmuls took 1.7 to 1.8 times as long for the next 4 to 5 us, at a granted clock of 0.50; behind the six others of 3.0 to 5.2 us it was 0.50 to 0.66 over the next 4 us.
- Gathers moved 340 GB/s while at work with 4.1 a group in pairs from four buffers (344 in the kernel before), 360 with 6.1 a group in threes and fours, 375 with the same spread over the group, and 374 with six buffers (MB of the gathers' queue over its share of the stretch).
- Matmuls with 32 columns of weights in four groups of the array: 16 records of 128 columns in 0.64 us at full clock, and 0.20 us idle at the return to full-width weights.
